# Gate and output weights in one shared home, fetched ahead; the first loads, attention's head and its last loads in another order

### What is the reference?

```python
def rmsnorm(x, g):
    xf = x.astype(jnp.float32)
    return (xf * lax.rsqrt(jnp.mean(xf * xf, -1, keepdims=True) + EPS) * g).astype(x.dtype)

# per layer (x: 16 x 2048 x 1024 float32, one layer)
h = rmsnorm(x, norm_mix)
rq, rk, rv, rg, nq, kcr, vcr, ksl, vsl, kwn, vwn, ngate, ga, gb = split(h @ w_in)
# retention: 4 heads, chunks of 128, a recurrent state per head, group norm, silu gate
y_a = retention(rq, rk, rv, rg, gn_g) @ w_ret_o
# sparse attention: 8 heads in 2 groups; softmax over compressed blocks, over the
# 8 selected blocks of 64 keys, and over a sliding window of 512; gated sum of the three
y_b = nsa(nq, kcr, vcr, ksl, vsl, kwn, vwn, ngate, ...) @ w_nsa_o
x = x + (sigmoid(ga) * y_a + sigmoid(gb) * y_b) @ w_out
# conv ffn: a, b = split(rmsnorm(x) @ w_up); causal depthwise conv of width 3 on a
x = x + (gelu(conv(a)) * b) @ w_down
out = rmsnorm(x, norm_final)
```

### What was edited?

- `WG` and `WO`, 16 KB of each partition, are allocated once for all passes. Pass A keeps its gate and retention output weights in them, pass B its gate and output weights, pass F six of the up weights and two of its row buffers. Pass A's SP stream fetches pass B's weights once its own last use is over, and pass B's `ldg` fetches four up weights into `WG`.
- Pass A: rows 0, gain, identity, then rows 1 to 3; the small constants for attention and the first stores of `hT` go out later; rows are loaded four ahead; `("rot", 0, 1)` comes after the two `val`.
- Each pass begins with one ACT instruction on a one-column tile (`warm`), with the function that the pass uses.
- Pass B: DVE clears only the query tiles of tile 0; the rest is cleared by POOL. The window keys and the selected keys have semaphores of their own, and the loads are in the order of use. Four of the eight gate pieces of tile 0 are in the head.
- The end of pass B: the squaring of pass F's first rows (`psq`) follows the last score product instead of the middle one.
- Pass F: the conv weights and biases are loaded in pass A; four up weights, rows 2 and 3, the gain, then the down weights, rows 0 and 1, and the final gain.

```diff
+            self.WG, self.WO = self.sb("WG", [128, 8192], BF16), self.sb("WO", [128, 8192], BF16)
+            self.cw, self.cb = self.sb("cw", [128, NFC * 3], F32), self.sb("cb", [128, NFC], F32)
...
+                self.wups += [self.WG[:, i * 2048:(i + 1) * 2048] for i in range(4)]
+                self.wups += [self.WO[:, i * 2048:(i + 1) * 2048] for i in (2, 3)]
...
 # pass A
-            if t >= 1:
+            if t >= 2:
                 fill += [("rot", t - 1, 1)]
             fill += [("val", t, 0), ("val", t, 1)]
+            if t == 1:
+                fill += [("rot", t - 1, 1)]
...
+            act.wait_ge(s_warm, 1)
+            eng.activation(out=self.warm[:], in_=self.warm[:], func=AF.Square)
...
-                        pool.wait_ge(s_const, 32)
+                        pool.wait_ge(s_x[k], 16)
...
+            load_x(0)
+            eng.dma_start(out=gmix[:], in_=self.g_mix_row).then_inc(s_gm, 16)
+            eng.dma_start(out=ident[:], in_=self.ident_d).then_inc(s_const, 16)
+            for k in (1, 2, 3):
+                load_x(k)
...
-            sp.wait_ge(s_one, 1)
-            for s in range(NSEQ):
-                for g in range(2):
-                    eng.dma_start(out=self.KCM[s][g][(96, 32)[g]:(100, 36)[g], 0:127], in_=self.cd["c_caug"]).then_inc(self.s_kc, 16)
-                    eng.dma_start(out=self.VCO[s][g][0:127, 64:97], in_=self.cd["c_ovl"]).then_inc(self.s_kc, 16)
...
+                elif lab == ("g", 1, 1, 1):
+                    sp.wait_ge(s_xn, 4)
+                    sp.wait_ge(s_gen, gi[lab])
+                    for k in range(4, 8):
+                        load_x(k)
+                    for t2 in range(2):
+                        eng.dma_start(out=self.hT_scr[:, :, t2 * TT:(t2 + 1) * TT], in_=hTs[t2][:]).then_inc(s_h[t2], 16)
+                elif lab == ("xn", 4, 0):
...                 the small constants for attention, cw and cb
...
+                    if t == NTL - 1:
+                        eng.dma_start(out=self.WO[:], in_=self.wout_scr).then_inc(self.s_wo, 16)
+                elif lab == ("ga", NTL - 1, 3):
+                    sp.wait_ge(s_gen, gi[lab])
+                    eng.dma_start(out=self.WG[:], in_=self.wgb_scr).then_inc(self.s_wg, 16)
 # pass B, the list
-        early = prologue(1)
-        run([], prologue(0) + early[0:1], [])
+        early, late = prologue(1), epilogue(0)
+        run([], prologue(0) + early[0:1] + [late[0][0:4]], [])
...
-                half = self.pairs[n][len(self.pairs[n]) // 2]
+                tail = self.pairs[n][-1]
+                waiting.append((("ldg", n), "SP", 0.0, [("gb", n, 6, 1)]))
...
-                    waiting.append((("psq", n, i), "ACT", 1.25, [("A",) + half, ("pld", n)]))
+                    waiting.append((("psq", n, i), "ACT", 1.25, [("A",) + tail, ("pld", n)]))
 # pass B, PE, ACT, DVE, POOL
-                    pe.wait_ge(s_kz[s], 1)
-                    pe.wait_ge(s_ks[s], 16 * 12)
+                    pe.wait_ge(s_kz[s], 2 if sel else 1)
+                    if sel:
+                        pe.wait_ge(s_ks[s], 16 * 7)
+                    else:
+                        pe.wait_ge(s_kw[s], 16 * 5)
...
+            eng.activation(out=self.warm[:], in_=self.warm[:], func=AF.Exp)
...
-            for bb in range(2):
-                for g in range(2):
-                    ins = eng.memset(QTs[bb][g][(64, 0)[g]:(96, 64)[g], :, :], 0.0)
-                ins.then_inc(s_zero, 1)
+            for g in range(2):
+                ins = eng.memset(QTs[0][g][(64, 0)[g]:(96, 64)[g], :, :], 0.0)
+            ins.then_inc(s_zero[0], 1)
             for k in range(2):
                 eng.memset(SELB[k][:], 0.0)
-            eng.memset(KWT[1][0][64:96, :], 0.0)
-            eng.memset(KST[1][1][32:64, :], 0.0)
-            eng.memset(KWT[1][1][0:64, :], 0.0).then_inc(s_kz[1], 1)
...
+            for s in (1, 0):
+                pool.settle(eng.memset(KWT[s][0][64:96, :], 0.0))
+                eng.memset(KWT[s][1][0:64, :], 0.0).then_inc(s_kz[s], 1)
...
+                eng.memset(KST[s][1][32:64, :], 0.0).then_inc(s_kz[s], 1)
 # pass B, SP
+            sp.wait_ge(s_zero[0], 1)
             positions(0)
...                 cmask, impB, caus, far
+            load_window(1)
+            load_selected(1)
+            sp.wait_ge(s_zero[1], 1)
             positions(1)
+            load_window(0)
+            load_selected(0)
-            eng.dma_start(out=wgb[:].rearrange("p k n -> p (k n)"), in_=self.wgb_scr).then_inc(s_wb, 16)
-            eng.dma_start(out=wout[:].rearrange("p k n -> p (k n)"), in_=self.wout_scr).then_inc(s_wb, 16)
...
+                elif kind == "ldg":
+                    sp.wait_ge(s_gen, ge[("gb", n, 6)])
+                    for f in range(16, 20):
                         eng.dma_start(out=self.wups[f], in_=self.wup_scr[f]).then_inc(self.s_wf[f], 16)
 # pass F
+            eng.activation(out=self.warm[:], in_=self.warm[:], func=AF.Gelu_apprx_tanh)
...
-                    act.wait_ge(s_c, 48)
...
-                    dve.wait_ge(s_c, 48)
...
-            for k in range(4):
-                load_rows(k)
+            for fc in (14, 15, 20, 21):
+                eng.dma_start(out=wups[fc], in_=self.wup_scr[fc]).then_inc(self.s_wf[fc], 16)
+            load_rows(2)
+            load_rows(3)
             eng.dma_start(out=gff[:], in_=self.g_ffn_row).then_inc(s_g, 16)
-            for dst, src in ((cw, self.convw), (cb, self.convb), (gfin, self.g_fin)):
-                eng.dma_start(out=dst[:], in_=src).then_inc(s_c, 16)
-            for fc in range(14, NFC):
-                eng.dma_start(out=wups[fc], in_=self.wup_scr[fc]).then_inc(self.s_wf[fc], 16)
+            sp.wait_ge(self.s_pturn, 32)
             for i in range(6):
                 f1 = min(NFC, 4 * i + 4)
                 eng.dma_start(out=wdn[:, 4 * i:f1, :], in_=wd[:, 4 * i:f1, :]).then_inc(s_wd[i], 16)
+            load_rows(0)
+            load_rows(1)
+            eng.dma_start(out=gfin[:], in_=self.g_fin).then_inc(s_c, 16)
```

More of the change, by code:

```diff
@@ L227, in build @@
                     self.st = st2
-                    self.alloc_x(3, self.X[0:1])
+                    self.alloc_x(3, self.X[0:1] + [self.WO[:, i * 2048:(i + 1) * 2048].bitcast(F32) for i in range(2)])
                     self.pass_f()
@@ L310, in pass_a @@
         SG = self.SG
-        w2 = self.w2s
+        w2 = [self.sb(f"w2_{k}", [128, 2, 64], BF16) for k in range(2)]
+        self.cb1 = [self.sb(f"cb1_{k}", [128, 2], F32) for k in range(2)]
         b1 = [self.sb(f"b1_{k}", [128, 2], F32) for k in range(2)]
@@ L831, in sp_body @@
                     self.load_cr(eng, 1, k)
[L832 to L836, removed]
+                if kind == "tr" and lab[2] == 1 and t >= 2:
                     sp.wait_ge(s_ta, tr_act[ti[lab]])
@@ L843, in sp_body @@
                     eng.dma_start(out=self.vw_scr[:, 2 * t:2 * t + 2, :], in_=vst[b][:, 1, :, :, :].rearrange("p s g d -> p s (g d)")).then_inc(s_kv[b], 16)
-                elif lab == ("zt", 1, 1):
+                elif lab == ("g", 1, 1, 1):
[6 more added lines that the diff above has]
+                elif lab == ("xn", 4, 0):
+                    sp.wait_ge(s_xn, 2 * t + 1)
+                    load_x(2 * t + 4)
+                    sp.wait_ge(s_one, 1)
+                    for s in range(NSEQ):
+                        for g in range(2):
+                            eng.dma_start(out=self.KCM[s][g][(96, 32)[g]:(100, 36)[g], 0:127], in_=self.cd["c_caug"]).then_inc(self.s_kc, 16)
+                            eng.dma_start(out=self.VCO[s][g][:, 64:97], in_=self.cd["c_ovl"]).then_inc(self.s_kc, 16)
                     for k in range(2):
@@ L847, in sp_body @@
                         eng.dma_start(out=posf[k][:], in_=self.posT[k]).then_inc(s_c2, 16)
+                    for dst, src in ((self.cw, self.convw), (self.cb, self.convb)):
+                        eng.dma_start(out=dst[:], in_=src).then_inc(s_c2, 16)
+                elif kind == "xn" and 2 * t + lab[2] + 4 < 2 * NTL and t >= 2:
+                    k = 2 * t + lab[2]
+                    sp.wait_ge(s_xn, k + 1)
+                    load_x(k + 4)
                 elif kind == "ya" and lab[2] == 3:
@@ L1076, in b_order @@
                 begin = early[1:]
+            if n == 1:
+                end = [late[0][4:], late[1]]
             if 4 <= n < 8:
@@ L1175, in pass_b @@
         s_act, s_dve = self.sem("a_act"), self.sem("a_dve")
-        s_c, s_zero, s_pool = self.sem("a_c"), self.sem("a_zero"), self.sem("a_pool")
+        s_c, s_pool = self.sem("a_c"), self.sem("a_pool")
+        s_zero = [self.sem(f"a_zero{i}") for i in range(2)]
         s_kz = [self.sem(f"a_kz{i}") for i in range(NSEQ)]
@@ L1179, in pass_b @@
         s_x = [self.sem(f"a_x{i}") for i in range(2)]
-        s_m, s_wb = self.sem("a_m"), self.sem("a_wb")
+        s_m = self.sem("a_m")
+        s_kw = [self.sem(f"a_kw{i}") for i in range(NSEQ)]
         s_ks = [self.sem(f"a_ks{i}") for i in range(NSEQ)]
```

(20 more changed lines are left out.)

80 lines of the change are left out of this document (33 added, 47 removed).

### What did one profiled run look like?

The page is one execution under the profiler, slowest core; times in us unless marked ns, Lnnn a source line. Parts: engine busy times, 40 slices in busy tenths (PEclk is TensorE's granted clock), DMA queues, the critical chain, the costliest instruction groups (busy, mean ns, idle before and its releaser), DMA issues. The chain is left out here.

```text
span 2498.2 us, 60806 instructions; the slowest of 8 cores (2487.0 to 2498.2 us)
## 1 busy us (share of the span) xinstructions
PE 2382.1 (95%) x20992; PEld 1751.3 (70%) x20992; DVE 1411.6 (57%) x3173; ACT 1326.9 (53%) x3148; POOL 362.7 (15%) x532
## 2 busy tenths in 40 slices
PE   6799999999998799999999997899999999999998
PEld 4577878778777466666667665577777777777776
DVE  2445545445454666676666663556666666655555
ACT  3445445445453667777777763444444544444444
POOL 1111112111011122222223231000000000000000
PEclk9899999999999899999999998899999999999999
DMA  9864665637327523323222225611112111111110
GB/s 180 141 117 82 109 111 92 103 89 117 90 54 173 164 61 92 96 88 95 61 81 66 70 77 165 199 43 43 44 53 67 44 43 44 50 45 43 43 44 35
DMA packets 189787, 213.38 MB, mean 85 GB/s; under 512 B 113904, under 2 KB 159088, under 8 KB 185488
## 3 DMA queue, kind: packets, MB, share of 16 engines
q1 hardware_dynamic: 185808, 171.63, 24.0%
q0 software_dynamic: 3680, 37.87, 11.2%
HBM read 182.28 MB, written 82.35 MB: 106 GB/s over the span
## 5 line engine op out<-in xcount | busy, mean ns | idle before, releaser
L1359 ACT ACTIVATE s_pe<-psf 128x512 bf16<-128x512 f32 x824 | 441.6, 605 | 161.2 <-PE psf L1277 104.6
L1735 PE MATMUL psf<-s_wdn,s_uT 128*128 128x512 bf16 x1408 | 306.5, 379 | 0.0
L1735 PEld LDWEIGHTS psf<-s_wdn,s_uT 128*128 128x128 bf16 x1408 | 137.8, 98 | 162.7
L1757 ACT COPY psf<-s_halo 128x2 f32<-128x2 f32 x308 | 50.7, 165 | 373.9 <-PE psf L1723 371.7
L445 PE MATMUL psf<-s_AR,s_hTA 128*128 128x512 bf16 x1024 | 233.4, 379 | 0.4 <-DMA s_AR<-w_in 0.4
L1803 DVE SCALAR_TENSOR_TENSOR s_t<-psf,s_cw,s_t 128x256 f32<-128x256 f32 x352 | 169.7, 482 | 103.9 <-ACT s_t L1760 100.0
L1767 ACT ACTIVATE s_ge<-s_t,s_cb 128x256 f32<-128x256 f32 x352 | 179.3, 509 | 57.2 <-DVE s_t L1804 55.6
L1804 DVE SCALAR_TENSOR_TENSOR s_t<-psf,s_cw,s_t 128x256 f32<-128x256 f32 x352 | 170.3, 484 | 40.0 <-DVE s_t L1803 4.1
L1292 PEld LDWEIGHTS bank<-s_VS,s_pe 128*128 128x128 bf16 x2176 | 127.5, 98 | 67.3 <-issue 6.0
L445 PEld LDWEIGHTS psf<-s_AR,s_hTA 128*128 128x128 bf16 x1024 | 99.4, 98 | 105.0 <-issue 0.8
L1760 ACT ACTIVATE s_t<-psf,s_cw 128x256 f32<-128x256 f32 x352 | 169.6, 482 | 0.6
(11 more groups left out here) (213 smaller groups left out, 4739.8 us busy)
## 6 DMA issues: line engine op xcount, KB each, us to landing
s_xt<-x SPq DMA_DIRECT2D x48, 512.0 KB, 4.3
x_scr<-s_xt SPq DMA_DIRECT2D x32, 512.0 KB, 4.0
out<-s_osb SPq DMA_DIRECT2D x32, 512.0 KB, 2.9
s_xt<-x_scr SPq DMA_DIRECT2D x24, 512.0 KB, 5.6
wup_scr<-w_up POOLq DMA_DIRECT2D x16, 704.0 KB, 13.1
s_X<-x SPq DMA_DIRECT2D x16, 512.0 KB, 6.3
hT_scr<-s_hTA SPq DMA_DIRECT2D x16, 512.0 KB, 14.2
ma_scr<-s_maT SPq DMA_DIRECT2D x16, 512.0 KB, 11.6
```

Source lines behind the costliest of these rows:

```text
L1359: eng.activation(out=pe_[(p - 1) % 7][:], in_=scb[(p - 1) % 3][:, :], func=AF.Exp, scale=0.125).then_inc(s_exp, 1)
L1735: ins = eng.matmul(pd[:, :], lhsT=uT[:, fc, sub * 128:(sub + 1) * 128], rhs=wdn[:, fc, half * 512:(half + 1) * 512], start=(fc == 0), stop ...
```

### What were the times without the change?

| | before |
|---|---|
| device time, median of 3 | 2500.01 us (2499.18 to 2500.12) |
| profiled execution, its own time | 2499.79 us |
| span of its slowest core | 2498.2 us (others 2487.0 to 2496.8 us) |
| PE busy | 2382.1 us, 95% of the span |
| PE weight loads busy | 1751.3 us, 70% |
| DVE busy | 1411.6 us, 57% |
| ACT busy | 1326.9 us, 53% |
| POOL busy | 362.7 us, 15% |
| mean granted PE clock, by core | 0.983 to 0.986 |
| DMA | 213.38 MB, mean 85 GB/s |

### What was predicted before the run?

PE is busy for 95% of the span, so time can only come from its gaps and the lower clock after them. Gains of 17, 10, 10, 6 and 2 us sum to 45 us: 2456 us, range 2441 to 2474.

### Did it help?

The kernel now needs 1.4% less time.

The kernel after takes 2468.51 us (median of 4, the lowest 2467.88), against 2499.86 us (median of 4) before: 31.4 us less. The ratio on record is 0.9864 with a 95% interval of 0.9824 to 0.9903; the two medians divide to 0.9875, well inside it.

What follows compares the result with a forecast made beforehand.

Steps and rivals of the forecast that it cites:

- Pass F, forecast 17 us: Into pass F: PE's 12.03 us stop for the conv weights goes, with the lower clock after it; 17 us gained.
- The end of pass B, forecast 10 us: End of pass B: PE's 7.0 us wait for exponentials, held by the squaring, goes, plus 3 us of clock; 10 us.
- Pass A, forecast 8 us: Pass A and its start: 6 us from weights, rows and stores, 2 us from gain and table; 8 us.
- The 2 us for gain and table at the start: At the very start of the kernel: 2 us gained for gain and table.
- The other 6 us: Pass A: SP stuck 43.23 us issuing small constants, PE later waiting 7.3 us, start bound by weights; 6 us gained.
- The head of pass B, forecast 10 us: Head of pass B: 6.53 us wait behind DVE's clears goes to POOL, four gate pieces fill the selection wait; 10 us.
- The strongest other way, 2506 us: Pass A's weights delayed some 19 us, attention's keys 30 us more by POOL's clears: 2506 us; chance of slower 0.02.

### Why was the prediction right in its range and 12.5 us too hopeful in its point?

Forecast were 2456 us with a range of 2441 to 2474, from a sum of 45 us in four places; measured were 2468.51 us, 31.4 us less than before. Figures below called means are means over the eight cores of a profiled execution; "lost" is the mean core span, against the kernel before on the same chip, less that of the change.

The main cause of the measured gain is that three stops went away or shrank, each shown by putting its part back alone. Pass F had to wait for the conv weights, the biases and the final gain behind 2.5 MB of rows and gain; with these loads in pass F again 14.9 us of mean core span were lost and pass F took 940.5 us, as before (940.6), where the change has 926.6. ACT had a squaring first in its stream whose rows and gain had not landed, with the exponentials for attention's last products behind it; with the squaring back in the middle 7.3 us were lost and the rest of pass B took 657.5 us, as before (657.2), where the change has 650.9. SP stood for tens of us on small loads issued while pass A's weights arrived, and the rows of the next tiles stood behind it; with the first stores and four small loads early again 9.2 us were lost and pass A took 798.2 us (800.6 before, 789.4 and 788.2 in two executions of the change). The three sum to 31.4 us, against 30.2 that the whole change gives in the same measure. The head of pass B, where the change moved most, gave nothing: its gain was eaten by waits that the change itself made.

- **Pass F, forecast 17 us: right for the slowest core.** The step was: a stop of 12.03 us, since ACT waits for three loads under one semaphore, and some 5 us of lower clock behind it. The stretch from PE's first matmul of pass F to the end became 16.9 us shorter, and the clock in its first 10 us was 1.00, where it had been 0.58 around and behind the stop. The forecast read the slowest core; over the eight cores the stop before was 9.3 to 12.3 us and the mean gain 14.0 us. Of the stop, the shared semaphore is the smaller part: before, the biases landed at about 1567.9 us and the final gain at 1570.5, so I estimate some 2.6 us for the final gain and the rest for the place of the small loads behind the rows.
- **The end of pass B, forecast 10 us: the mechanism right, the size too high.** PE's wait of 7.0 us on the exponentials is gone, and with the squaring put back a wait of 6.58 us was there again. But the whole of pass B behind its head became only 5.9 us shorter (mean 6.3). The 7.0 us stop and the 0.65 clock behind it did go; that stretch runs at 1.00. What the term left out is that the squaring, now last but for the final exponentials, still holds those: PE waits 2.2 us for them, where it waited 0.7. And the clock in the 10 us behind the last score products is 0.90 and in the next 10 us 0.93, where it had been 1.00. From these rows I estimate 1.5 us of wait and 1.4 us of clock given back, so the term was to be 7, not 10; with the squaring's place put back alone 7.3 us were lost.
- **Pass A, forecast 8 us: the direction right, the size too low, and part of the reason wrong.** PE was through 11.4 us earlier (mean 11.2). The 2 us for gain and table at the start came about as forecast: PE's first wait for a normalised tile is 9.0 to 10.8 us on the eight cores, where it was 11.0 to 12.6. The other 6 us were put on SP's standing 43.23 us on the issue of the small constants, with stores and rows behind it, and on PE's wait of 7.3 us later, as if moving those constants were what counts. The wait did go (0.4 us now). Put back among the first loads, in their new form of 128 rows, they held nobody and the time stayed (2468.34 us). What held SP there was that the overlap constant, loaded four times between them, had 127 rows; but 128 rows alone in the kernel before gave only 3.1 us (2.0 in mean span), since SP was then held 49.33 us on a load of 16 KB further on. With the first stores and four small loads early and all else as in the change, 9.2 us of mean span were lost: that these went behind the weights is what counted. Whether 127 rows would have held SP in their late place as well was not tried.
- **The head of pass B, forecast 10 us gained, 3.3 us lost (mean 0.2 lost): the step that failed.** The step was that a wait of 6.53 us behind three clears of key tiles would go, since POOL takes them, and that four gate pieces would fill PE's wait for the selection. It did go: the first compressed score waits for nothing. What the prediction put at nothing without a reason was the fetch that the change is named after. SP issues its transfers in the order of its stream, and the 2 MB of output weights, not used until the first output projection, were put ahead of the first two hidden tiles, which PE needs at once. SP took 11.74 us to issue those tiles and PE waited 8.6 us for them, then 3.1 us for the positions of tile 1, which the new order put behind 2.3 MB of keys and values. That is 11.7 us of new waits, against 13.3 us missing in this stretch on this core, the one of the eight with the longest first wait (4.8 to 8.6 us).
- **The strongest other way, 2506 us: did not come.** It had weights late by 19 us in pass A and keys late behind POOL's clears. PE's longest wait for a weight in pass A was 2.4 us, and the keys were never waited for. It looked for the danger in the transfers that the change delays, and not in those that it advances.

That the head's loss comes from the order of issue was shown by moving only the fetch and the positions. With the fetch behind the hidden tiles the 8.6 us went and PE started pass B 1.9 us after pass A, but it then waited 4.0 us for tile 0's positions, and the kernel was about 2 us better. With the fetch behind all key loads, where the kernel before had it, mean core span fell by 6.0 us and the time to 2462.15 us against 2465.05 for the change in the same rounds. With tile 1's positions ahead of the keys as well it was 2459.45 us, 38.7 us of mean span below the kernel before where the change has 30.2, and the slowest core had no DMA wait left in the head. The head's mean went from 95.6 us (95.1 in a second execution of the change) to 93.0, 89.1 and 87.1 in these three steps, 8.3 us below the 95.4 of the kernel before: the gain that was forecast there was real, and the fetch and the positions hid it.

On a DMA that covers 127 partitions the Trainium skill, in "DMA: Bandwidth & Descriptors", section "Why a DMA increments its semaphore by 16 and not by 1", says that the number of engines is the largest up to 16 that divides the slowest dimension of both access patterns, so that 127 partitions put everything on one engine and 128 use all 16. The traces agree as far as they can: SP stood 43.23 us on a small load between loads of 127 rows of 66 bytes, and with 128 rows, one more, none of the eight issues took over 0.7 us. They do not show which engines a load used.

The same page, in "Two DMAs through the same engine are not ordered", says that within one queue of one engine descriptors start in order. By that rule a load behind 2 MB starts after them on every engine that both use, whatever its own size, and the traces agree: the positions of a tile are 16 KB in four transfers, and PE of the slowest core waited 4.0 us for tile 0's behind the fetch and 5.3 us for tile 1's behind the keys, and for neither when they went ahead of both. The runs moved only the order of issue; whether the loads behind stood strictly in line or shared the engines with the 2 MB they do not tell apart.

What stays open: how the 9.2 us in pass A divide between SP's being held and 1 MB of stores among the weights; the run with the stores and loads early again lost them by other waits than the kernel before had. What is left to the rest of pass A's changes is small: in that run pass A was 2.4 us shorter than before, and the wait at the start alone is about 2 us shorter. The two value products ahead of tile 0's last rotation were never moved alone. The moving of DVE's clears to POOL and the four gate pieces were not tried alone either.

### What carries over to other kernels?

A fetch made early for later use is safe only behind everything that the next stage needs first: here PE waited 8.6 us at the start of the next pass, where it had waited 1.0, behind 2 MB not yet needed, and the wait went along with the fetch until it stood behind all that the head needs. A small input can come as late as the large transfers ahead of it (biases of 11 KB landed 9.5 us after their issue), so read for each stage which load lands last, under which semaphore, and what stands ahead of it in the queue. An instruction in an in-order stream that waits for a transfer holds all that stands behind it; put it behind the work that another engine waits for.

### What did the runs show of the hardware?

- Among four loads of 127 partitions and four of 4 partitions, issued in turn while weights arrived, single issues held SP for 43.23 and 31.35 us, and the held ones were of 4 partitions; with 128 partitions in place of 127 all eight were issued in 0.33 to 0.68 us each.
- Once about 1 MB of stores with runs of 512 bytes stood in SP's queue under the stream of weights, one of the first two small loads behind them held SP for 44.60 us (1 KB) in one run and 49.33 us (16 KB) in another. That the stores are the cause was not tried alone.
- The eight cores of one execution differ by 5 to 16 us though they do the same work, so a change of 6.0 us in their mean showed as 2.9 us in the time of the slowest.
